# Hybrid layer with 32 experts: projection kept in the accumulators' banks, down biases per expert, a new order on TensorE

### What is the reference?

```python
h = concat([meta_tokens, x])                      # (272, 1024), 16 meta tokens first
proj = rms_norm(h, attn_norm_w) @ w_in
u_conv, q_lat, kv_lat, g_lin = split(proj)
y_conv = conformer_conv(u_conv, ...)              # depthwise over 31 taps, layer norm, silu, product
y_mla = mla(q_lat, kv_lat, pos, ...)              # latent attention, 8 heads
g = sigmoid(g_lin + gate_b)
h = h + (g[0] * y_conv + g[1] * y_mla) @ w_out
xt = rms_norm(h, ffn_norm_w)
logits = xt @ router_w + router_b                 # 32 experts
top_val, top_idx = top_k(logits, 4); gates = softmax(top_val)
# for each expert e, over the rows of the tokens that chose it:
gu = xb @ w_gate_up[e] + b_gate_up[e]             # w_gate_up (32, 1024, 2048) float32
gl = minimum(gu[:, :1024], 7); u = clip(gu[:, 1024:], -7, 7)
act = (u + 1) * (gl * sigmoid(1.702 * gl))
ys = (act @ w_down[e] + b_down[e]) * gate         # w_down (32, 1024, 1024) float32
h = h + segment_sum(ys)                           # back to the tokens
return h[16:]                                     # (256, 1024)
```

### What was edited?

The rows of the first 128 tokens stay in PSUM as the output projection left them, and x is added to them in the last copy; x is loaded once more for that, behind the last weights. The other 128 tokens still get the residual by products with the identity, placed earlier. The down biases are no longer one group of products over all experts: `biasgu` holds them in two blocks of rows, and each expert's down group starts with a product of its own. TensorE's order around the experts' hand-overs is another, and so is the order of the last pieces: expert 30's down pieces come ahead of expert 31's gate_up. The core of the diff, unchanged parts and helpers left out:

```diff
 def gate_up_piece(n, c):
 
+    if n == E - 1:
+        return PER * n + c
     return PER * n - 2 + c if n else c
 
 
 def down_piece(n, h):
 
-    return PER * n + 8 + h if n < E - 1 else PER * E - 2 + h
+    if n >= E - 2:
+        return PER * n + 4 + h
+    return PER * n + 8 + h
...
+            rounds = (E - 2) // ROUND - 1
+            with sp.Fori(0, rounds) as it:
                 for k in range(RING10, RING10 + ROUND * PER):
                     e, piece = piece_number(k)
                     sp.wait_ge(S.used, ROUND * PER * it + (k - RING10 + 1))
                     load(ROUND * it + e, piece, k % RING10)
-            sp.wait_ge(S.used, PER * E - 2 - RING10 + 1)
-            load_piece(PER * E - 2)
-            sp.wait_ge(S.used, PER * E - 1 - RING10 + 1)
-            load_last()
+            for k in range(RING10 + ROUND * PER * rounds, PER * E):
+                sp.wait_ge(S.used, k - RING10 + 1)
+                if k < PER * E - 1:
+                    load_piece(k)
+                else:
+                    load_last()
+            sp.wait_ge(S.used, piece_use(E - 3, DC - 1))
+            sp.dma_start(x_end, x[0:P, :]).then_inc(in_end, 16)
...
+                pool.dma_start(biasgu[E * (2 + o):E * (3 + o), 0:512], a["b_down"][0][:, 512 * o:512 * (o + 1)]
+                               ).then_inc(in_bias, 16)
...
-            def residual(t, c):
-
-                mm(total(t, c), ident, h1[:, t, c * 512:(c + 1) * 512], start=True, stop=False, skip_group_check=True)
+            def residual(t, c, first, last):
+
+                mm(total(t, c)[:, first:last], ident, h1[:, t, c * 512 + first:c * 512 + last], start=(first == 0), stop=False,
+                   skip_group_check=True)
...
             turn_state(OUT_PARTS[4])
+            residual(1, 0, 0, 256)
             pe.wait_ge(S.hT_last, 1)
             router(1, 6, KD)
             gather_first(0)
@@ -763,21 +779,17 @@
             fill(("rank", 1))
             filled(("rank", 1), mm(small_bank[:, RANK + E:RANK + 2 * E], tri, maskt[:, 1, :], start=False, stop=True,
                                    skip_group_check=True))
+            b = fill("cnt")[:, 0:E]
+            mm(b, ones, maskt[:, 0, :], start=True, stop=False)
+            filled("cnt", mm(b, ones, maskt[:, 1, :], start=False, stop=True))
+            residual(1, 0, 256, 512)
             gather_first(1).then_inc(S.gathered, 1)
+            residual(1, 1, 0, 512)
...
-            def down_biases():
-
-                pe.wait_ge(S.gateT_ready, 1)
-                pe.wait_ge(in_bias, 64)
-                for t in range(2):
-                    for c in range(2):
-                        mm(total(t, c), gateT[0:E, t * P:(t + 1) * P], bdown[0:E, c * 512:(c + 1) * 512],
-                           start=False, stop=False, skip_group_check=True)
...
-            def biases(i, first):
-
+            def biases(n, p, first):
+
+                if first:
+                    pe.wait_ge(S.built, n + 1)
+                    pe.wait_ge(S.g_ready, n)
+                    pe.wait_ge(S.a_step, 2 * n - 1)
                 for half in range(2):
                     for o, b in ((0, G), (1, U)):
-                        last = mm(b[64 * half:64 * half + 64, :], pick[i][E * o:E * (o + 1), :],
+                        last = mm(b[64 * half:64 * half + 64, :], pick[p][E * o:E * (o + 1), :],
                                   biasgu[E * o:E * (o + 1), half * 512:half * 512 + 512], start=first, stop=not first)
                 return last
 
-            def gate_up(n, i, pieces, bias_last=False):
-
-                if not bias_last:
-                    biases(i, True)
-                    pe.wait_ge(S.xe_ready, n + 1)
+            def gate_up_part(i, c, piece, first=False, last_stops=True):
+                slot, loads = piece
+                pe.wait_ge(in_slot[slot], loads)
+                for j in range(GR):
+                    k = GR * c + j
+                    for o, b in ((0, G), (FF, U)):
+                        for half in range(2):
+                            last = mm(b[64 * half:64 * half + 64, :], xe[i][:, k, :],
+                                      slot_gu[slot][:, j, o + half * 512:o + half * 512 + 512],
+                                      start=(k == 0 and first), stop=(k == KD - 1 and last_stops))
+                return last
+
+            def gate_up(n, i, pieces):
+
+                pe.wait_ge(S.xe_ready, n + 1)
                 for c in range(GC):
-                    if bias_last:
-                        pe.wait_ge(*((S.xe_half, 1) if c == 0 else (S.xe_ready, 1)))
-                    if bias_last and c == GC - 1:
-                        for t in range(2):
-                            for part in range(2):
-                                residual(t, part)
-                    slot, loads = pieces[c]
-                    pe.wait_ge(in_slot[slot], loads)
-                    for j in range(GR):
-                        k = GR * c + j
-                        for o, b in ((0, G), (FF, U)):
-                            for half in range(2):
-                                last = mm(b[64 * half:64 * half + 64, :], xe[i][:, k, :],
-                                          slot_gu[slot][:, j, o + half * 512:o + half * 512 + 512],
-                                          start=(k == 0 and bias_last), stop=(k == KD - 1 and not bias_last))
-                    if c == GC - 1 and bias_last:
-                        pe.wait_ge(S.built, 1)
-                        pe.wait_ge(in_bias, 64)
-                        last = biases(i, False)
-                    last.then_inc(S.used, 1)
+                    gate_up_part(i, c, pieces[c]).then_inc(S.used, 1)
...
-            def down(n, pieces, in_pieces=False):
+            def down(n, p, pieces, in_pieces=False):
                 pe.wait_ge(S.aT_ready, n + 1)
+                for c in range(2):
+                    rows_of = slice(E * (2 + c), E * (3 + c))
+                    mm(Y[64 * c:64 * c + 64, :], pick[p][rows_of, :], biasgu[rows_of, 0:512], start=True, stop=False)
...
-                                      slot_dn[slot][:, j, c * 512:(c + 1) * 512], start=(h == 0 and j == 0),
+                                      slot_dn[slot][:, j, c * 512:(c + 1) * 512], start=False,
...
-            gate_up(0, SIDE[-1], gu_of(0), bias_last=True)
-            b = fill("cnt")[:, 0:E]
-            mm(b, ones, maskt[:, 0, :], start=True, stop=False)
-            filled("cnt", mm(b, ones, maskt[:, 1, :], start=False, stop=True))
-            turn(0, SIDE[-1])
-            pe.wait_ge(S.gate_ready, 2)
-            b = fill("gt")
-            for t in range(2):
-                last = nc.tensor.transpose(b[0:E, t * P:(t + 1) * P], gate[:, t, :], ident)
-            filled("gt", last)
-            down_biases()
+            first = SIDE[-1]
+            for c in range(GC):
+                pe.wait_ge(*((S.xe_half, 1) if c == 0 else (S.xe_ready, 1)))
+                if c == GC - 1:
+                    turn(0, first)
+                last = gate_up_part(first, c, gu_of(0)[c], first=True, last_stops=False)
+                if c == GC - 1:
+                    pe.wait_ge(S.built, 1)
+                    pe.wait_ge(in_bias, 80)
+                    last = biases(0, ROUND - 1, False)
+                last.then_inc(S.used, 1)
             gather(1, SIDE[0])
-            turn(1, SIDE[0])
-            turn_act(0)
+            biases(1, 0, True)
             with pe.Fori(0, (E - 2) // ROUND) as it:
                 more = 16 * (ROUND * PER // RING10) * it
                 for u in range(ROUND):
                     n, after = ROUND * it + (1 + u), SIDE[(u + 1) % ROUND]
                     gate_up(n, SIDE[u], gu_of(1 + u, more))
+                    turn(n, SIDE[u])
+                    turn_act(n - 1)
                     gather(n + 1, after)
-                    down(n - 1, dn_of(u, more))
+                    down(n - 1, (u - 1) % ROUND, dn_of(u, more))
+                    biases(n + 1, (u + 1) % ROUND, True)
                     scatter(n - 1, SIDE[u - 1])
-                    turn(n + 1, after)
-                    turn_act(n)
-            gate_up(E - 1, SIDE[0], gu_of(E - 1))
-            down(E - 2, dn_of(E - 2))
-            scatter(E - 2, SIDE[-1])
+            turn_act(E - 2)
+            down(E - 2, ROUND - 1, dn_of(E - 2))
+            pe.wait_ge(S.xe_ready, E)
+            for c in range(GC):
+                gate_up_part(SIDE[0], c, gu_of(E - 1)[c]).then_inc(S.used, 1)
+                if c == 0:
+                    scatter(E - 2, SIDE[-1])
+                if c == 1:
+                    turn(E - 1, SIDE[0])
             turn_act(E - 1)
-            down(E - 1, dn_of(E - 1), in_pieces=True)
+            down(E - 1, 0, dn_of(E - 1), in_pieces=True)
             scatter(E - 1, SIDE[0])
...
+            turned_out(0, SIDE[-1])
             sigmoid(0)
-            turned_out(0, SIDE[-1])
```

(112 more changed lines are left out.)

### What does the profiler show before the change?

The page is one execution under the profiler, slowest core; times in us unless marked ns, Lnnn a source line. Parts: engine busy times, 40 slices in busy tenths (PEclk is TensorE's granted clock), DMA queues, the critical chain, the costliest instruction groups (busy, mean ns, idle before and its releaser), DMA issues.

```text
span 1150.2 us, 15200 instructions
## 1 busy us (share of the span) xinstructions
PE 1074.7 (93%) x6275; PEld 479.8 (42%) x6275; DVE 268.1 (23%) x700; ACT 159.1 (14%) x328; POOL 7.8 (1%) x19
## 2 busy tenths in 40 slices
PE   8999999999999899998999989999999997999886
PEld 6788785533333233332333333333333332333232
DVE  1688742431112011220221111111111110121001
ACT  3453341300000000000000000000000000000001
POOL 1000000000000000000000000000000000000000
PEclk9999999889999899999999999999999998999999
DMA  9933298469999999999999999999999999999994
GB/s 289 334 95 110 74 337 362 188 242 428 428 427 427 426 427 428 427 429 425 427 428 426 428 426 428 428 427 427 428 428 428 428 428 423 427 427 427 427 428 176
DMA packets 54125, 432.06 MB, mean 376 GB/s; under 512 B 5107, under 2 KB 23870, under 8 KB 29102
## 3 DMA queue, kind: packets, MB, share of 16 engines
q1 hardware_dynamic: 53392, 430.51, 90.5%
q0 software_dynamic: 304, 0.43, 0.2%
q10 hardware_dynamic: 366, 0.15, 0.1%
HBM read 430.03 MB, written 1.05 MB: 375 GB/s over the span
## 4 chain that ended last, share of the span: by engine, by line
PE 75%; DMA 19%; issue 2%; ACT 2%; DVE 1%; SPq 0%; DVEq 0%; ACTq 0%
PE psum L830 30%; DMA arena<-in_w_down 19%; PE psum L856 15%; PE psum L617 5%; PE psum L866 5%; PE psum L527 4%; PE psum L792 3%; PE psum L808 3%; PE psum L665 2%; PE psum L692 2%; ACT arena L1139 1%; PE psum L843 1%; PE psum L801 1%; PE psum L608 1%; DMA arena<-in_x 0%
## 5 line engine op out<-in xcount | busy, mean ns | idle before, releaser
L830 PE MATMUL psum<-arena 128*64 128x512 f32 x2048 | 458.6, 605 | 10.1 <-DMA arena<-in_w_gate_up 9.4
L830 PEld LDWEIGHTS psum<-arena 128*64 128x64 f32 x2048 | 145.6, 139 | 322.2 <-issue 301.0
L856 PE MATMUL psum<-arena 128*64 128x512 f32 x1024 | 228.9, 596 | 11.8 <-DMA arena<-in_w_down 11.1
L1446 DVE TENSOR_SCALAR arena<-psum 128x512 f32<-128x512 f32 x32 | 22.1, 692 | 749.8 <-PE psum L830 738.5
L856 PEld LDWEIGHTS psum<-arena 128*64 128x64 f32 x1024 | 70.0, 137 | 145.2 <-issue 124.2
L1130 ACT ACTIVATE arena<-arena 128x512 f32<-128x512 f32 x32 | 20.2, 630 | 516.7 <-DVE arena L1446 516.7
L866 PE MATMUL psum<-arena 64*128 64x512 f32 x256 | 63.6, 615 | 21.9 <-ACT arena L1139 21.9
L617 PE MATMUL psum<-arena 128*128 128x256 f32 x256 | 59.0, 380 | 0.3 <-ACT arena L1022 0.3
L792 PEld LDWEIGHTS psum<-arena 128*128 128x128 bf16 x1488 | 46.2, 99 | 25.8 <-issue 25.8
L808 PE MATMUL psum<-arena 32*64 32x512 f32 x256 | 37.1, 651 | 17.3 <-issue 17.3
L1139 ACT COPY arena<-psum 128x512 f32<-128x512 f32 x32 | 18.7, 585 | 241.2 <-PE psum L856 241.2
(11 more groups left out here) (224 smaller groups left out, 521.7 us busy)
## 6 DMA issues: line engine op xcount, KB each, us to landing
arena<-in_w_gate_up SPq DMA_DIRECT2D x128, 2048.0 KB, 33.5
arena<-in_w_down SPq DMA_DIRECT2D x63, 2048.0 KB, 32.4
arena<-in_w_in SPq DMA_DIRECT2D x9, 1024.0 KB, 6.4
arena<-in_w_in SPq DMA_DIRECT2D x8, 512.0 KB, 9.0
arena<-in_w_out SPq DMA_DIRECT2D x2, 2048.0 KB, 12.5
arena<-in_w_o_mla SPq DMA_DIRECT2D x1, 2048.0 KB, 11.7
arena<-in_conv_pw_w SPq DMA_DIRECT2D x1, 2048.0 KB, 16.2
arena<-in_w_down SPq DMA_DIRECT2D x4, 512.0 KB, 39.7
```

What stands on the lines that cost most here:

```text
L830: last = mm(b[64 * half:64 * half + 64, :], xe[i][:, k, :], slot_gu[slot][:, j, o + half * 512:o + half * 512 + 512], start=(k == 0 and bi ...
L856: last = mm(Y[64 * c:64 * c + 64, :], aT[:, j, 64 * h:64 * h + 64], slot_dn[slot][:, j, c * 512:(c + 1) * 512], start=(h == 0 and j == 0), ...
L1446: ts(g_s, G, LIMIT, None, ALU.min).then_inc(S.g_ready, 1)
```

### How fast was the old version?

| what | value |
| --- | --- |
| time, median of three runs | 1152.18 us (1149.8 to 1155.86) |
| the profiled execution's own time, and its span | 1151.99 us, 1150.2 us |
| TensorE busy (matmuls) | 1074.7 us, 93% of the span |
| VectorE, ScalarE busy | 268.1 us, 159.1 us |
| moved by DMA | 432.06 MB, mean 376 GB/s |
| DMA rate in most 40ths of the span from the tenth on | 423 to 429 GB/s |
| DMA rate in the seventh, eighth and ninth 40th | 362, 188, 242 GB/s |
| chain that ended last | TensorE 75%, DMA 19% |
| TensorE's work from one expert's gate_up to the next, where no DMA is waited for | 26.95 us (276.88 to 303.82 us) |

### What happened to the run time?

Faster: a run takes 1.1% less time than it did.

The changed kernel takes 1140.72 us (median of 4 runs, 1139.79 to 1141.38); the kernel before took 1154.02 us beside it (4 runs, 1149.8 to 1156.21). The ratio is 0.989, with a 95% interval from 0.9867 to 0.9913: 13.3 us faster by the medians. The profiled execution's span went from 1150.2 to 1139.0 us, 11.2 us less.

A forecast was written before the change was run, and what follows sets the result against it. The prediction took the weight stream, not TensorE, to bound the kernel from the first expert on. 1152.2 us less 13 us at the start and 4 us at the end gave 1135 us, range 1128 to 1143 us.

The forecast's parts named there:

- the second stand-still: Weight stream, about 244 to 253.6 us before: expected to vanish, since the four refills last until about 240 us.
- the stream bounds the kernel and TensorE only eats up its stock: From the first expert on: weights take 29.4 us an expert against TensorE's 26.95 us, so TensorE waits for weights.
- The gain at the start: Expert 1's gate_up near 235 us, first release at 237 to 239 us: the stream runs some 13 us ahead.
- The step that failed: Kernel's end: expert 31's activation runs while the last two pieces land; products end 2 us after the stream, about 4 us gained.
- A bias product group: Each expert's down group: added products take 0.55 us and stay under the stream's 29.4 us.
- the way that the prediction named to no gain: TensorE binds throughout; 32 added bias products cost 17 us not returned by covered hand-overs: about 1153 us; same 0.04, slower 0.03.

### Why was the prediction nearly right in its sum and wrong about the end?

**The main cause: the weight stream, which sets the end, no longer stands still behind the first expert.** The forecast had named this. Before, the loads of weights stood at 3 GB/s from 245 to 250 us and resumed at 253.7 us, because expert 1 released its first slot only then; changed, the same stretch shows 436 GB/s. The stand-still ahead of it, with all ten slots full, also ended 4.0 us sooner (loads issued again at 217.6 in place of 221.7 us). At expert 30's last gate_up piece the kernel is 15.4 us ahead (1072.99 against 1088.43 us). With 17.4 us of products that nobody reads put in front of expert 1's gate_up, the second stand-still came back and the kernel took 1157.1 us in place of 1140.7 us. With only the 5.56 us of the old bias group made short, the kernel before resumed its stream 5.07 us earlier and was 5.2 us faster. Fewer loads of instructions are not the cause: the changed kernel has 63 packets of them, the kernel before 54.

**That the stream bounds the kernel and TensorE only eats up its stock held.** Leaving out all down biases, 35.3 us of TensorE's work, lowered the median by 2.2 us; TensorE's waits for weights grew by 22.3 us instead. The stream's rate, 423 to 430 GB/s in each 40th of the span from the tenth to the last but one, was the same before and after. The Trainium skill, "DMA: Bandwidth & Descriptors", section "Where 436 GB/s comes from", names a ceiling of 435 GB/s for the ports through which transfers enter SBUF; the 427 GB/s here agree with a stream close under it, and exceed the about 358 GB/s that the same section gives a core for loads from HBM.

**The gain at the start was forecast at 13 us and was 15.4 us.** The forecast let the refills of the freed slots begin near 220 us; they began at 217.6 us, and these 2.4 us are what it missed. (It also had expert 0's fourth slot released near 231 us and expert 1 starting near 235 us, where 229.2 and 231.8 us were measured; that doesn't count, as the fifth slot came free at 235.6 us while the refills still ran.) It had left the clock out. Before, TensorE's granted clock fell to 0.50, 1.2 GHz, near 210 us, after idle times of 0.15 and 0.52 us and a row of short products, stayed there until 220.2 us, and expert 0's first three pieces took 12.84 us. In the changed kernel the count and the residual's products stand there, the granted clock was 1.00, 2.4 GHz, and the pieces took 10.52 us. Of the 4.0 us by which the refills began earlier, 1.7 us are the earlier start of these pieces (213.75 against 215.48 us), and the other 2.3 us agree with the faster products. That the added products kept the clock up is read from these rows; no run tested it alone.

**The step that failed is the end: 4 us were to be won, 4.2 us were lost.** The prediction said that with expert 30's down pieces ahead of the last gate_up, expert 31's activation would run while the last two pieces land, and the last down products would end 2 us after the stream. The activation did run in that time, but the products ended 9.4 us after the last weights' landing (1131.4 against 1122.0 us); before it was 5.0 us (1142.6 against 1137.6; the forecast reckoned 6.2 us, from the stream's last byte). Two things were overlooked.

First, the last gate_up now stands so late in the stream that its products end at 1115.9 us: with the down biases left out, TensorE still had to wait until 1112.4 us for that gate_up's last piece. From 1115.9 us the activation, its turn and ScalarE's copy take 4.3 us that no other product covers, where expert 30's down products had covered them. So they are done at 1120.2 us, 1.8 us before the last weights land, with 8.1 us of bias and down products still to do. An estimate from these rows: even at full clock these would have ended 6.3 us after the landing, and not 2 us.

Second, in that gap, 2.91 us with nothing to do on TensorE and 0.68 us more after four short products, the granted clock went to 0.50, so bias and down of the last expert took 11.2 in place of 8.1 us. Three products that nobody reads, put in the gap, kept the clock at 1.00 and brought the group to 8.1 us and the kernel to 1137.7 us. The old order of the last pieces alone brought 1137.5 us, with 55.2 us from expert 30's last gate_up piece to the end of the last products in place of 58.4 us. So 3.1 of the 4.2 us are the clock; the 1.1 us left over are about the 1.0 us of the last expert's bias products, which no run tested alone.

**A bias product group was put at 0.55 us and takes 1.0 us**, four passes of 512 columns at about 0.25 us each. In the experts' loop that is covered, as forecast. So the way that the prediction named to no gain, a TensorE that lags throughout, did not come about, but it came nearer than the text allowed: TensorE's waits for weights fell from 20.5 us in the kernel before (11.1 for down, 9.4 for gate_up) to 6.0 us. An estimate from that: of a still earlier stream TensorE could have used about 6 us.

**In sum**, 15.4 us won and 4.2 us lost are the 11.2 us by which the spans differ; the medians differ by 13.3 us, within the spread of the kernel before (1149.8 to 1156.2 us). Two errors of the prediction, a start put 2.4 us too low and an end with the wrong sign, 8.2 us off, cancelled in part: 1135 us were forecast, 1140.7 us measured. That this lies inside the range is owed in part to luck.

### What carries over to other kernels?

Where a ring of loads sets the end, look for the moments at its start when every slot is full or the next release is far off: a microsecond of work moved from in front of that release came back as a microsecond at the end, while 35 us of work behind it cost about 2 us. Before reordering the last pieces of a stream, write down what covers each hand-over of the last item, and read the granted clock there: a gap of some 3 us on TensorE was followed by products at half the clock, which cost 3.1 us, and filling it with products that nobody reads brought these back.

### What did the runs show of the hardware that was not expected?

Waits of TensorE at the head of its loop went together with loads of instructions. In the kernel before, the queue of instruction loads moved 54 packets, 0.88 MB, about 16.3 KB each, and TensorE waited four times at the head of its loop, 17.3 us in all; the changed kernel has 63 packets and five waits, 21.4 us. With the group of bias products taken out of the kernel before, ten TensorE matmuls (and the waits around them) fewer ahead of the same loop, there were 18 packets and no such wait, and the kernel took 1137.7 us in place of 1153.1 us, though its stream restarted only 6.35 us earlier. The differences, 36 and 45 packets, are nine for each wait. With the same group kept but only 8 columns wide, 54 packets and four waits came back. The Trainium skill, "Advanced Engine Details and Errata", section "ISA Cache", gives TensorE 128 KB for instructions in lines of 16 KB; the packets' size agrees with such lines.

In the kernel with 18 packets the stream also took 874.8 us from its second restart to its last byte (247.4 to 1122.2 us) and not 882.6 us (253.7 to 1136.3 us in the kernel before). These 8 us are already there at expert 30's last gate_up piece, which TensorE awaited until 826.6 us after the restart and not until 834.7 us. The half-rate end of the stream was missing too: every traced kernel with 54 packets or more shows about 9 us at a DMA share near 0.5 at the end of the stream, the one with 18 none. Stretches of the kernel before:

```profile
1128.00:1130.00 2.00, 2.00 (x10) 0.60 (x10) 0.00 (x0) 0.00 (x0) 0.00 (x0) 1.00 0.45 188
1130.00:1132.00 2.00, 1.48 (x8) 0.29 (x4) 0.00 (x0) 0.47 (x1) 0.00 (x0) 1.00 0.51 209
```

That the loads of instructions hold up a part of the DMA engines, which then end later than the others, would fit; it is argued from these rows and not shown, and a changed kernel with its code in another place was not tried.
